# Trunk kernel: U stage in two column pairs, its products between the transposes, table transposes in the first branch turn, GLU gates first

**Profile.** The page is one execution under the profiler, slowest core; times in us unless marked ns, Lnnn a source line. Parts: engine busy times, 40 slices in busy tenths (PEclk is TensorE's granted clock), DMA queues, the critical chain, the costliest instruction groups (busy, mean ns, idle before and its releaser), DMA issues.

```text
span 3006.8 us, 46802 instructions
## 1 busy us (share of the span) xinstructions
PE 2958.4 (98%) x16222; PEld 2536.1 (84%) x16222; DVE 2062.7 (69%) x3163; ACT 1468.9 (49%) x1975; POOL 129.8 (4%) x191
## 2 busy tenths in 40 slices
PE   6999999999999999999999999999999999999999
PEld 5888888888888888888878888888888888888887
DVE  5999766665766565655699996666767656555666
ACT  4556555454544444444455655555435444444443
POOL 5000011110000000000000000001000000000000
PEclk9999999999999999999999999999999999999999
DMA  8656567676565555555556566776765555555554
GB/s 275 170 157 172 154 181 198 178 206 211 204 204 195 195 188 188 182 195 195 168 155 160 158 169 169 195 194 179 218 218 182 189 188 182 195 195 183 191 186 153
DMA packets 672970, 562.17 MB, mean 187 GB/s; under 512 B 20761, under 2 KB 637569, under 8 KB 671873
## 3 DMA queue, kind: packets, MB, share of 16 engines
q1 hardware_dynamic: 668688, 548.48, 60.5%
q10 hardware_dynamic: 4208, 12.74, 1.1%
HBM read 552.78 MB, written 8.39 MB: 187 GB/s over the span
## 4 chain that ended last, share of the span: by engine, by line
PE 92%; DVE 5%; POOL 1%; ACT 1%; issue 1%; ACTq 0%; DMA 0%; DVEq 0%; POOLq 0%
PE banks L1488 22%; PE banks L1503 22%; PE banks L1491 11%; PE banks L1505 11%; PE banks L1513 7%; PE banks L1514 7%; PE banks L1515 7%; PE banks L1781 2%; DVE lo L986 1%; PE banks L1783 1%; DVE st L1154 1%; DVE scan_t L1230 0%; DVE rows L1143 0%; DVE blocks L1238 0%; POOL sc L317 0%
## 5 line engine op out<-in xcount | busy, mean ns | idle before, releaser
L986 DVE TENSOR_TENSOR lo<-raw,hi 128x1024 fp32r<-128x1024 f32 x1016 | 1222.3, 1239 | 427.5 <-ACT hi L631 397.9
L631 ACT ACTIVATE hi<-raw 128x1024 fp32r<-128x1024 f32 x884 | 904.9, 1053 | 542.1 <-PE banks L1505 288.0
L1503 PE MATMUL banks<-xs,hi 128*128 128x512 f32 x2816 | 886.4, 396 | 2.9 <-DVE xs L1091 2.9
L1488 PE MATMUL banks<-xs,hi 128*128 128x512 f32 x2544 | 807.6, 399 | 6.6 <-DVE lo L986 4.7
L1505 PEld LDWEIGHTS banks<-xs,lo 128*128 128x128 f32 x2816 | 529.0, 188 | 124.8
L1491 PEld LDWEIGHTS banks<-xs,lo 128*128 128x128 f32 x2544 | 479.0, 188 | 113.3
L1505 PE MATMUL banks<-xs,lo 128*128 128x256 f32 x2816 | 553.4, 278 | 0.0
L1491 PE MATMUL banks<-xs,lo 128*128 128x256 f32 x2544 | 501.2, 278 | 0.0
L1503 PEld LDWEIGHTS banks<-xs,hi 128*128 128x128 f32 x2816 | 430.0, 189 | 5.7 <-DVE xs L1091 3.9
L1488 PEld LDWEIGHTS banks<-xs,hi 128*128 128x128 f32 x2544 | 388.9, 189 | 14.6 <-issue 8.2
L1513 PE MATMUL banks<-hi,hT 128*128 128x512 f32 x704 | 274.0, 389 | 0.0
(11 more groups left out here) (216 smaller groups left out, 2603.1 us busy)
## 6 DMA issues: line engine op xcount, KB each, us to landing
raw<-in_ffn_w_gate_up SPq DMA_DIRECT2D x176, 1024.0 KB, 5.1
raw<-in_w_in SPq DMA_DIRECT2D x160, 1024.0 KB, 7.6
raw<-in_ffn_w_down SPq DMA_DIRECT2D x88, 1024.0 KB, 5.3
raw<-in_w_o SPq DMA_DIRECT2D x32, 1024.0 KB, 5.3
raw<-in_mem_w_kv SPq DMA_DIRECT2D x16, 1024.0 KB, 5.7
raw<-in_sb_w_out SPq DMA_DIRECT2D x32, 512.0 KB, 4.1
raw<-in_ssm_w_out SPq DMA_DIRECT2D x32, 256.0 KB, 4.5
raw<-in_mem_w_out SPq DMA_DIRECT2D x32, 256.0 KB, 4.8
```

Of the source, the lines that this page charges most:

```text
L631: act.activation(hi[:, hl_slot(ph, c, h), :], raw[:, slot, h * HALF:(h + 1) * HALF], ACT.Copy).then_inc(hi_ready, 1)
L986: dve.tensor_tensor(lo[:, s, :], raw[:, slot, h * HALF:(h + 1) * HALF], hi[:, s, :].bitcast(F32), ALU.subtract).then_inc(lo_ready, 1)
L1488: pe.matmul(dst[:, :], hi[:, s, k * P:(k + 1) * P], x_t[:, k0 + k, :], start=first and k == 0, stop=False)
L1503: pe.matmul(bank[base + j], hi[:, s, at[j]], xs[:, k, :], start=k == 0, stop=False)
```

**Old kernel.**

| | before |
|---|---|
| median of 3 runs (lowest to highest) | 3010.62 us (3010.21 to 3011.47) |
| the profiled execution: time, span | 3008.55 us, 3006.8 us |
| granted TensorE clock, mean | 0.997 |
| TensorE matmul busy | 2958.4 us (98%) |
| VectorE busy | 2062.7 us (69%) |
| ScalarE busy | 1468.9 us (49%) |
| GpSimd busy | 129.8 us (4%) |
| chain that ended last | TensorE 92%, VectorE 5%, GpSimd 1%, ScalarE 1%, issue 1% |
| one low half, L986 on VectorE | 1239 ns, 1016 times |
| one high half, L631 on ScalarE | 1053 ns, 884 times |
| 1 MB of w_in, from issue to landing | 7.6 us (median) |
| mean DMA rate | 187 GB/s |

**Task.**

```python
proj = x @ w_in[l] + b_in[l]          # q, k, v (8 heads of 128) | u_ssm (512) | q_mem (512) | 3 gates (3 x 2048)
sb   = stick_breaking_attention(q, k, v)
y    = s5(u_ssm, ...)                 # 32 groups, 64 complex states each, a scan over 256 steps
g    = gelu(y); a, b = split(g @ w_glu); p_ssm = (a * sigmoid(b)) @ ssm_w_out
mm   = softmax(q_mem @ k_mem.T * scale) @ v_mem      # k_mem, v_mem = split(mem @ w_kv)
merged = sig(g0) * (sb @ sb_w_out) + sig(g1) * p_ssm + sig(g2) * (mm @ mem_w_out)
x = layer_norm(alpha * x + merged @ w_o)
x = layer_norm(alpha * x + (silu(x @ w_gate) * (x @ w_up)) @ w_down)
```

**Modification.** The U stage has four tiles in place of two: u of the state space and q of mem as one pair of columns, v and k of mem as the other, each in two chunks. In the first layer a pair step follows each transpose of x and mem, from four transposes behind; x comes in four loads and mem in two, with the U chunks between them. In the second layer the pair with mem runs ahead of the norm's transposes, and the pair with x behind each of them. A branch turn works out the u, q and k tiles of the next turn, at its end, so BL has 6 tiles. The eight table transposes run within the first branch turn, which is taken out of the loop; table 0 goes straight to its place, and the others are copied and stored by ScalarE. The products for `b_bar` move from GpSimd to VectorE, the copies to `b_blk` to ScalarE, and the softmax scaling from GpSimd to ScalarE. The three first gates run ahead of the GLU products, two of them and a half within BL. The reused banks of the U stage and of the state inputs change with it. The diff, cut to its core:

```diff
--- before.py
+++ after.py
 PHASES = {
-    "U": (1, [1, 2], [1, 1]),
+    "U": (1, [0, 1, 2, 3], [2] * 4),
     "BR": (3, [0, 1, 2, 3, 0, 1, 2, 3, 1, 2], [1] * 10),
-    "BL": (1, [0, 1, 2, 3, 0, 1, 2, 3], [1] * 8),
-    "GLU": (1, [0, 1, 2, 0, 1, 3], [1, 1, 4, 4, 1, 3]),
+    "BL": (1, [0, 1, 2, 3, 0, 1], [1] * 6),
+    "GLU": (1, [2, 3, 0, 1, 2, 3], [1, 1, 1, 4, 4, 3]),
     "G": (15, [0, 1, 2, 3], [1, 3, 1, 1]),
     "WO": (2, [0, 1, 2, 3] * 2, [1] * 8),
     "FF": (11, [0, 1, 2, 3] * 3, [1] * 12),
 }
 ORDER = ["U", "BR", "BL", "GLU", "G", "WO", "FF"]
-TILES = {"U": 2, "BR": 10, "BL": 8, "GLU": 14, "G": 6, "WO": 0, "FF": 4}
+TILES = {"U": 4, "BR": 10, "BL": 6, "GLU": 14, "G": 6, "WO": 0, "FF": 4}
...
-GLU_BANK = {2: 2, 3: 3, 4: 4, 5: 7, 6: 2, 7: 3, 8: 4, 9: 7}
+GLU_BANK = {3: 2, 4: 3, 5: 4, 6: 7, 7: 2, 8: 3, 9: 4, 10: 7}
+INIT_SPLITS = {3: (0,), 4: (1,), 8: (2,), 12: (3,), 16: (4,), 20: (5,), 24: (6,), 28: (7,), 30: (8,), 31: (9,)}
+NORM_SPLITS = {2: (6,), 6: (7,), 10: (8,), 14: (9,)}
...
-        BU, Z, S, VO, Y = bank[2:6], bank[4], bank[5], bank[6], bank[7]
+        BU, Z, S, VO, Y = (bank[2], bank[3], bank[4], bank[6]), bank[4], bank[5], bank[6], bank[7]
+        U_BANK = ((6, 7, 4, 5), (4, 5, 6, 7))
...
+            def load_x(q):
+                sp.dma_start(rows[:, :, 512 * q:512 * q + 512],
+                             x.rearrange("b (m p) d -> p (b m) d", p=P)[:, :, 512 * q:512 * q + 512]).then_inc(x_in[q], 16)
+
+            def load_mem(q):
+                sp.dma_start(mem_rows[:, :, 1024 * q:1024 * q + 1024],
+                             mem.rearrange("b (m p) d -> p (b m) d", p=P)[:, :, 1024 * q:1024 * q + 1024]
+                             ).then_inc(mem_in[q], 16)
...
+                of_mem = (w_mem, MEMW), (w_mem, 0)
+                of_x = (w, 3 * SBW), (w, 3 * SBW + SSMW)
                 if l == 0:
+                    load_x(0)
+                    load("U", 0, 0, 0, two_columns(*of_x, 0))
+                    for q in range(1, 4):
+                        load_x(q)
+                    load("U", 0, 0, 1, two_columns(*of_x, 8))
+                    for h in range(2):
+                        load_mem(h)
+                        load("U", 0, 0, 2 + h, two_columns(*of_mem, 8 * h))
                     load_ssm(0)
                     load_ssm(1)
+                else:
+                    for c in range(4):
+                        load("U", l, 0, c, two_columns(*(of_x if c > 1 else of_mem), 8 * (c % 2)))
...
-                    cols = [(w, (t + (3 * SBW + SSMW) // P) * P), (w_mem, t * P),
-                            (w, t * 256), (w, t * 256 + SBW), (w, t * 256 + 2 * SBW),
+                    cols = [(w, t * 256), (w, t * 256 + SBW), (w, t * 256 + 2 * SBW),
                             (w, t * 256 + P), (w, t * 256 + SBW + P), (w, t * 256 + 2 * SBW + P)]
                     if ph == "BR":
-                        cols += [(w_mem, (t + (MEMW // P + 1)) * P), (w, (t + (3 * SBW // P + 1)) * P)]
+                        cols += [(w_mem, (t + 1) * P), (w_mem, (t + (MEMW // P + 1)) * P),
+                                 (w, (t + (3 * SBW // P + 1)) * P), (w, (t + ((3 * SBW + SSMW) // P + 1)) * P)]
...
-                load_gate("GLU", 0, 0, 0, 0)
-                load_gate("GLU", 0, 0, 1, 1)
-                load_glu(2, 0)
-                load_glu(3, 1)
-                load_gate("GLU", 0, 0, 2, 4)
+                for b in range(3):
+                    load_gate("GLU", 0, 0, b, b)
+                load_glu(3, 0)
+                load_glu(4, 1)
...
+            def early_half(j):
+                if j < 8:
+                    hi_half("U", 0, 0, j // 2, j % 2)
+                else:
+                    branch_half(0, j % 2)
+
...
+                for j in INIT_SPLITS.get(k, ()):
+                    early_half(j)
...
+                def table(q):
+                    act.wait_ge(tab_T, q + 1)
+                    if q == 0:
+                        act.activation(tab[:].rearrange("p a c -> p (a c)"), bank[2][:, :], ACT.Copy).then_inc(tab_out, 1)
+                        return
+                    s = (q - 1) % 5
+                    if q > 5:
+                        act.wait_ge(tab_saved[s], 16)
+                    act.activation(stage[:, s, :], bank[2 + q % 2][:, :], ACT.Copy).then_inc(tab_out, 1)
+                    act.wait_ge(tab_out, q + 1)
+                    act.dma_start(tab_save[q], stage[:, s, :]).then_inc(tab_saved[s], 16)
...
-                if k == KD - 1:
+                for j in INIT_SPLITS.get(k, ()):
+                    early_half(j)
+                if k == 7:
                     exp(8, 6, 22, 23)
                     assert count[0] == DT_STEPS, count
-                if k == KD:
-                    for h in range(2):
-                        lo_half(PHASES["U"][1][0], h, h, h)
+                if k == 22:
+                    dve.wait_ge(setup, F_STEPS)
+                    dve.wait_ge(bc_in, 16 * 8)
+                    bar(0, b_nat[:, 0], f_re, ALU.mult)
+                    bar(1, b_nat[:, 1], f_im, ALU.mult)
+                if k == 23:
+                    bar(2, b_nat[:, 1], f_re, ALU.mult)
+                    bar(3, b_nat[:, 0], f_im, ALU.mult)
+                if k == 25:
+                    dve.wait_ge(bar_step, 4)
+                    bar(0, b_bar[:, 0], b_bar[:, 1], ALU.subtract)
+                    bar(2, b_bar[:, 2], b_bar[:, 3], ALU.add)
...
+                    if which and k % 4 == 0:
+                        weight_half(l + 1, 4 + k // 4)
+                    if which and k == 14:
+                        branch_half(l + 1, 0)
...
+            def early_turn(k):
                 src = rows if k < KD else mem_rows
-                if k == 0:
-                    pe.wait_ge(x_in, 16)
-                if k == KD:
-                    pe.wait_ge(mem_in, 16)
+                if k < KD and k % 4 == 0:
+                    pe.wait_ge(x_in[k // 4], 16)
+                if k >= KD and k % 8 == 0:
+                    pe.wait_ge(mem_in[(k - KD) // 8], 16)
                 if k >= 4:
                     pe.wait_ge(init_lo, k - 3)
                 for m in range(TT):
-                    ins = pe.transpose(bank[4 + k % 4][:, m * P:(m + 1) * P],
+                    ins = pe.transpose(bank[k % 4][:, m * P:(m + 1) * P],
                                        src[:, m, (k % KD) * P:(k % KD + 1) * P], ident[:])
                 ins.then_inc(init_T, 1)
-            pe.wait_ge(par_in, 16 * 12)
-            for a, n in ((0, 116), (1, 116), (2, 64)):
-                ins = pe.transpose(bank[0][:, a * P:a * P + n], par_nat[0:n, a, :], ident[0:n, 0:n])
-            ins.then_inc(par_T, 1)
-            pe.wait_ge(ssm_out, 1)
-            pe.wait_ge(par_out, 2)
-            pe.wait_ge(init_lo, 2 * KD)
+
+            for k in range(4):
+                early_turn(k)
+            for k in range(2 * KD):
+                if k + 4 < 2 * KD:
+                    early_turn(k + 4)
+                pe.wait_ge(init_lo, k + 1)
+                if k == KD:
+                    pe.wait_ge(par_out, 2)
+                kk = k % KD
+                pair_k("U", 0, 0, k // 8, kk, 4 if k < KD else 6, kk == KD - 1, xs if k < KD else mT)
...
+                if which:
+                    for k in range(KD):
+                        if k == 14:
+                            for k2 in range(4):
+                                turn(k2)
+                        pair_k("U", l + 1, 0, k // 8, k, 4, k == KD - 1, mT)
...
                     half(0, xs, 0)
-                    pe.wait_ge(tab_b_full, n * 16 + 16)
+                    first_table(0)
+                    first_table(1)
+                    if first:
+                        half(0, xs, 1)
+                        pe.wait_ge(tab_out, 2)
...
+                    gemm(1, xs)
+                    first_table(2)
+                    first_table(3)
+                    half(2, xs, 0)
+                    first_table(4)
+                    first_table(5)
+                    half(2, xs, 1)
...
+                        for h in range(2):
+                            product("GLU", l, 0, 1, h, bank[1], xs, 8 * h, h == 0, h == 1)
                     else:
+                        gemm(7, mT)
...
+                        product("GLU", l, 0, 2, 0, bank[0], xs, 0, True, False)
+                    else:
+                        gemm(8, xs)
                         half(9, xs, 0)
-                    pe.wait_ge(tab_c_full, n * 16 + 16)
...
-                for h in range(2):
-                    product("GLU", l, 0, 4, h, bank[0], xs, 8 * h, h == 0, h == 1)
-                pe.wait_ge(glu_lo, 4 * l + 4)
                 pe.wait_ge(o_lo, 12 * (l + 1) + 1)
-                branch_products("GLU", 0, 5, 11)
+                branch_products("GLU", 0, 5, 11, ((2, mmT), (1, ssmT)), (glu_lo, 4 * l + 4))
...
```

(182 more changed lines are left out.)

353 lines of the change are left out of this document (175 added, 178 removed).

**Forecast.** TensorE, 98% busy, was taken to bound the kernel, so gains come only from its idle or slow stretches. Start-up 15, norm 3 and GLU 1 sum to 19 us: 2991 us, range 2983 to 3001.

**Effect.** The kernel needs nearly the same time, 0.19% less.

| | before | after |
|---|---|---|
| median of 20 runs (lowest to highest) | 3011.22 us (3008.63 to 3013.86) | 3005.22 us (3003.33 to 3008.60) |
| the profiled execution: time, span | 3008.55, 3006.8 us | 3007.56, 3005.7 us |
| its mean granted clock | 0.997 | 0.995 |
| TensorE, VectorE busy | 2958.4, 2062.7 us | 2962.2, 2048.4 us |
| ScalarE, GpSimd busy | 1468.9, 129.8 us | 1478.3, 132.1 us |

The ratio is 0.9981 (0.9975 to 0.9988): 6 us faster, where 19 or 20 were forecast. The two profiled executions lie only 1.0 us apart: the one of the kernel before is faster than all 20 timed, the one of the changed kernel slower than all but one. The traces therefore show where each term went, and the medians how much is left.

What follows compares the result with a forecast made beforehand.

Steps and rivals of the forecast that it cites:

- GLU and the last branch turn: Gates first give more prefetch, but one tile less covers the same scan on a full VectorE: 0.5 us gained per layer.
- The waits of 3.7 us for low halves: GLU: TensorE waited 3.7 us for low halves in each layer; running the gates first was to give more prefetch.
- Start-up: Main term: four U tiles interleaved with transposes, VectorE setting the end, first turn near 47 us; net 17 less 2 us.
- the eight table transposes: Start-up: eight table transposes come back inside the first branch turn, costing about 7 us.
- the table stores: Start-up: waits behind the table stores take 2 us off the net gain of 17 us.
- The norm: Between the layers: a second memory tile ahead of the norm fills TensorE's idle time; 3 us gained.
- The six more weight halves of VectorE: Norm between the layers: VectorE gets six more halves there, set against the filled TensorE time; 3 us gained.
- The strongest way to the other side: Start-up, norm, last turns: VectorE and ScalarE fall behind, b and c tables land late; 8 us per place gives 3015 us.

**Why the prediction was wrong.**

**The main cause.** The change was forecast at 2991 us (2983 to 3001), 19 us faster, and gave 6 us (3005.22 against 3011.22). In the two profiled executions it won 9.0 us in start-up and 4.4 us in the norm between the layers, and gave back 9.9 us in the last branch turn and GLU of the two layers and 2.3 us in the third branch turn. That leaves 1.2 us, the difference of this pair; the medians lie 5 us further apart, and which terms that changes no trace shows. The main cause is that TensorE now waits for the scan in the last branch turn. Two tiles had been moved out of this turn and one more gate in, so that one tile less stands ahead of the scan's result. TensorE came to the state outputs at 318.2 us, while VectorE, busy all the time, ended the scan at 321.7 us. Before, TensorE had come 4.5 us behind the scan. With part of that scan left out the changed kernel took 2997.3 us, 7.7 us less; with the same part left out of the kernel before nothing could be measured (ratio 0.9993, 0.9984 to 1.0002).

**GLU and the last branch turn: the step that failed.** The prediction said "the last branch turn has one tile less to cover the same scan on a full VectorE" and priced the whole at a gain of 0.5 us per layer. The mechanism was right and the sign of its term wrong: -4.8 and -5.1 us. A row could have sized it. The old kernel did the scan's last step at 315.8 us and used it at 320.3: 4.5 us of slack, and a tile is 5.6 us. VectorE saved nothing by the move: between the state inputs and the end of the scan it takes eight tiles in both kernels, and it writes 17 low halves of weights where it wrote 15. Counted from the state inputs of the turn, the end of the scan went from 55.5 to 57.0 us, and TensorE's arrival at its outputs from 60.0 to 53.5 us. The waits of 3.7 us for low halves did go, as forecast; 1.4 us of them had stood ahead of the outputs and brought TensorE there sooner still, and 1.7 us of new waits came behind, in GLU (1.2 us for a branch product, 0.5 us for `ssmT`).

**The clock in that wait was not priced.** The granted clock was 0.54 from 320 to 325 us, so that 16 small products took 1.93 us in place of 1.07 and the half gate behind them 4.5 in place of 2.9 us. With 14 useless products in the wait the clock stayed up and the stretch was 2.0 and 2.3 us shorter, for 3.4 us more work in each layer.

**Start-up: the second step that failed.** As forecast, the four U tiles were done under the transposes. But the prediction had VectorE's busy time set the end and the first branch turn start near 47 us, net 15 us. It started at 56.4 us and 9.0 us were gained. VectorE was not the limit by its work (33.8 us by 50 us, where 33.1 and 8.6 more would be 41.7), but by its order: it stood 5.1 us, until 40.4 us, for the last load of the c matrices, with transposed blocks ready behind it, TensorE then stood 3.9 us, and the products behind that ran at half pace:

```profile
34.57 0.75 DVE L1103 TENSOR_TENSOR mT<-banks,mT 128x256 fp32r<-128x256 f32 x2
40.44 1.33 DVE L1098 TENSOR_TENSOR b_bar<-b_nat,sc 128x512 f32<-128x512 f32 x2 [5.12 <-DMA c_nat<-in_ssm_c_im]
```

These are VectorE's own rows of the changed kernel; L1098 are the products for `b_bar`. Moving those products later gained nothing by itself (3006.5 us), since ScalarE emptied the U tiles only after four copies that depend on them, and the branch waits for the tiles. With those copies moved too, the branch started at 51.5 us, the second turn's state inputs came 4.7 us sooner, and the kernel took 3001.3 us. Inside the first turn less was lost than forecast: the eight table transposes, priced at 7 us, took 3.3 us, and TensorE did not wait for the table stores, priced at 2 us.

**The norm** was forecast at 3 us and gave 4.4: TensorE was busy 9.12 of 10 us where it had been 7.64, at a full clock in place of 0.83. The six more weight halves of VectorE, which were to take some of it, came to five (ten in place of five between the end of FF and the first state inputs), and they did not hold TensorE: in that stretch VectorE was busy 8.42 of 10 us, against 9.20.

**Not foreseen: a stop of VectorE for 5.4 us** at the first jump back of the loop of branch turns, with which the third turn of layer 0 is 2.3 us longer (68.0 us against 65.75). Over the profiles the turn lengthens as the stop does: 67.45 us with a stop of 4.8 us, 68.08 us with one of 5.5 us. The loop of layer 0 runs from turn 1 since turn 0 was taken out of it. The stop is not there in layer 1, nor before the change. The Trainium skill, "Runtime: NRT & Kernel Launch", section "Instruction fetch mechanics", says that a taken branch to a place outside what has been fetched must wait until it is fetched. The traces fit: the profile names no semaphore for the stop, all six profiles of the changed kernel and its variants have it, with 4.8 to 5.5 us, and in each of them one packet of 8 KB on an instruction queue moves during the stop (at 198.4 us in the changed kernel), where the kernel before has none. But no run here took the jump away, so the cause is not shown.

**The strongest way to the other side**, named as VectorE and ScalarE falling behind and the b and c loads landing late, at 8 us per place, was the right kind of loss in two places of three. It came to about 5 us in each of the two last turns, and to 6 us less gain in start-up, where VectorE did stand for the c load; in the norm there was none.

**What to carry to other kernels.**

When work is moved off a stage, look up how much later its slow helper's result is used than it is ready: before the change that slack was 4.5 us, and a tile of 5.6 us was taken out of it. A hole that opens on TensorE can cost more than its length, as the clock may fall with it; a few useless products in the hole won 2 us per layer here. In a chain of engines that each work in order it pays to place a step that depends on a late load behind all that does not, on each engine of the chain: doing it on VectorE alone gained nothing, doing it on ScalarE too brought the first branch turns 4.5 us forward in the trace and took some 3 us off the measured time.

**What the runs showed of the hardware.**

- The clock does not fall in every hole of the same length. After a wait of 3.57 us for the scan in layer 0 it was 0.54 in the changed kernel's profiled execution, and after one of 3.56 us, in the kernel with both start-up steps moved, it stayed at 1.00, and BL and GLU took 89.6 in place of 91.6 us. The times of the 20 executions of the changed kernel go with their mean clock: two at a mean clock of 0.998 took 3003.3 us on average, three at 0.997 3004.4 us, thirteen at 0.996 3005.7 us, two at 0.995 3008.1 us. With the holes filled, all seven had 0.998 and lay within 1.7 us. The Trainium skill, "TensorE: Matmul & The Clock Gate", section "What's actually happening", says of a kernel's start that the number of matmuls run at the low clock varies from run to run of one kernel. The traces show the same in the middle of start-up: from 38 to 54 us the granted clock was 0.68 in one profiled execution of the changed kernel and 0.79 in another.
- "issue" in a list of waits can hide a true wait. The same wait for the scan was "issue" with 3.57 us, and "DVE scan" with 0.28 us once there was work right ahead of it.
